# Two quads of seven block products in place of one in chunks 2 to 7 of gate and up

**Profiler page.** One profiled execution on the slowest core, in us unless ns is written; L12 is line 12 of the kernel. 1 busy time (PEld: TensorE's weight loads), 2 busy tenths in 40 slices (PEclk: granted clock), 3 DMA queues, 4 the chain that ended last, 5 costly groups with the idle time before them and its releaser, 6 DMA issues.

```text
span 1896.1 us, 28377 instructions
## 1 busy us (share of the span) xinstructions
PE 1878.8 (99%) x10382; PEld 1602.2 (85%) x10382; DVE 1428.4 (75%) x1601; ACT 980.6 (52%) x1112; POOL 66.9 (4%) x93
## 2 busy tenths in 40 slices
PE   9999999999999999999999999999999999999997
PEld 8888888888888888999999888888888888888886
DVE  5777777777788896677766967677777777688887
ACT  5555555555455553545744534455555555455452
POOL 0000000000000001300131100000000000000000
PEclk9999999999999999999999999999999999999999
DMA  8555566656655584755442067546665555646654
GB/s 304 168 183 177 190 211 213 211 203 217 206 177 189 204 312 118 222 181 150 130 135 91 23 205 261 178 129 213 212 211 188 188 178 198 222 134 222 216 184 188
DMA packets 185375, 357.50 MB, mean 189 GB/s; under 512 B 11328, under 2 KB 23616, under 8 KB 184272
## 3 DMA queue, kind: packets, MB, share of 16 engines
q1 hardware_dynamic: 183600, 347.43, 54.6%
q0 software_dynamic: 1696, 8.99, 1.4%
HBM read 354.28 MB, written 2.10 MB: 188 GB/s over the span
## 4 chain that ended last, share of the span: by engine, by line
PE 95%; DVE 3%; issue 1%; ACT 1%; DMA 0%; POOLq 0%; POOL 0%; DVEq 0%; ACTq 0%
PE acc L628 22%; PE acc L630 21%; PE acc L629 21%; PE acc L652 3%; PE acc L656 3%; PE acc L654 3%; PE acc L1268 3%; PE acc L1266 3%; PE acc L1267 3%; PE tp L1310 1%; PE tp L1312 1%; PE tp L1311 1%; PE tp L1192 1%; PE acc L1310 1%; PE acc L1312 1%; PE acc L1311 1%
## 5 line engine op out<-in xcount | busy, mean ns | idle before, releaser
L1149 DVE TENSOR_TENSOR wlo<-raw,whi 128x1024 fp32r<-128x1024 f32 x248 | 303.3, 1223 | 173.5 <-ACT whi L1142 168.4
L628 PE MATMUL acc<-whi,xT 128*128 128x512 f32 (+2 forms) x1132 | 429.9, 380 | 0.8 <-ACT zab L2095 0.4
L630 PE MATMUL acc<-whi,xT 128*128 128x512 f32 (+2 forms) x1132 | 426.1, 376 | 0.0
L629 PE MATMUL acc<-wlo,xT 128*128 128x512 f32 (+2 forms) x1132 | 425.8, 376 | 0.0
L1142 ACT ACTIVATE whi<-raw 128x1024 fp32r<-128x1024 f32 x248 | 262.9, 1060 | 257.3 <-PE acc L630 159.3
L616 DVE TENSOR_TENSOR wlo<-raw,whi 128x1024 fp32r<-128x1024 f32 (+2 forms) x239 | 277.6, 1169 | 154.3 <-ACT whi L600 152.5
L600 ACT ACTIVATE whi<-raw 128x1024 fp32r<-128x1024 f32 (+2 forms) x239 | 238.0, 1005 | 227.6 <-PE acc L630 159.9
L628 PEld LDWEIGHTS acc<-whi,xT 128*128 128x128 f32 x1132 | 212.6, 188 | 42.4 <-issue 1.7
L630 PEld LDWEIGHTS acc<-whi,xT 128*128 128x128 f32 x1132 | 212.5, 188 | 39.0
L629 PEld LDWEIGHTS acc<-wlo,xT 128*128 128x128 f32 x1132 | 212.7, 188 | 37.8
L628 PE MATMUL acc<-whi,hT 128*128 128x512 f32 x352 | 137.3, 390 | 0.8 <-DVE wlo L616 0.8
(11 more groups left out here) (432 smaller groups left out, 3376.7 us busy)
## 6 DMA issues: line engine op xcount, KB each, us to landing
raw<-in_ffn_w_down_dram SPq DMA_DIRECT2D x176, 512.0 KB, 6.9
raw<-in_ffn_w_up_dram SPq DMA_DIRECT2D x175, 512.0 KB, 8.1
raw<-in_ffn_w_gate_dram SPq DMA_DIRECT2D x174, 512.0 KB, 4.4
raw<-in_w_in_dram SPq DMA_DIRECT2D x48, 512.0 KB, 3.9
raw<-in_w_out_dram SPq DMA_DIRECT2D x32, 512.0 KB, 6.5
raw<-in_w_in_dram SPq DMA_DIRECT2D x32, 260.0 KB, 2.8
raw<-in_w_in_dram SPq DMA_DIRECT2D x16, 456.0 KB, 7.1
raw<-in_w_q_idx_dram SPq DMA_DIRECT2D x8, 512.0 KB, 3.9
```

The source lines that it names most:

```text
L628: pe.matmul(o, hi, w_hi[:, s, k, 0:width], start=first and k == 0, stop=False, skip_group_check=seeded)
L629: pe.matmul(o, hi, w_lo[:, s, k, 0:width], start=False, stop=False, skip_group_check=seeded)
L630: ins = pe.matmul(o, lo, w_hi[:, s, k, 0:width], start=False, stop=last and k == UNIT_KT - 1, skip_group_check=seeded)
L1149: dve.tensor_tensor(lo[:, s], src, hi[:, s].bitcast(F32), ALU.subtract).then_inc(lo_done, 1)
```

**Starting point.**

| | before |
|---|---|
| time, median of 3 | 1897.35 us |
| profiled execution, own time | 1897.86 us |
| its span in the profile | 1896.1 us |
| TensorE matmul busy (PE) | 1878.8 us, 99% |
| VectorE busy (DVE) | 1428.4 us, 75% |
| ScalarE busy (ACT) | 980.6 us, 52% |
| chain that ended last | PE 95%, DVE 3%, issue 1%, ACT 1% |
| granted TensorE clock, mean | 0.998 |

**Computes.**

```python
def swiglu(x, w_gate, w_up, w_down):
    return (jax.nn.silu(x @ w_gate) * (x @ w_up)) @ w_down
...
    h = layer_norm(ALPHA * h + 0.5 * swiglu(h, ffn1_w_gate[l], ffn1_w_up[l], ffn1_w_down[l]), ...)
    mix = hybrid_mixer(h, ...)
    h = layer_norm(ALPHA * h + mix, ...)
    h = layer_norm(ALPHA * h + 0.5 * swiglu(h, ffn2_w_gate[l], ffn2_w_up[l], ffn2_w_down[l]), ...)
```

**Patch.** Chunks 2 to 7 get two quads, units (4, 6) and (5, 7), in place of the one of units 6 and 7; chunks 8 to 10 keep one. Such a chunk has 8 plain units and 14 block products, 22 items where there were 19. The two quads' block products of one kind are added into the same accumulator, so the copies and seeds are as many as before. The weights' sums are T1 to T4 of each quad. P3 of both quads stands first in its chunk, and "times" (gate times up) and U4 (the first up seed), which stood at the chunk's start, come after the low parts of items 0 and 1 of the next chunk. The gate is `Silu` on ScalarE, `gate_part` is gone, and a constant of the down product is 0.5 in place of 0.25.

```diff
-    here = [gate[0], ("P2", 0, 0), gate[1], ("P3", 0, 0), gate[2], ("P4", 0, 0), *gate[3:]]
-    ahead = up[:2]
-    ahead += [("P1", 0, 0), up[2], ("P5", 0, 0), ("P6", 0, 0), up[3], ("P7", 0, 0), *up[4:]]
...
+        (_, b), (_, b2) = quads
+        return ([("P3", 0, 0), ("P3", 1, 0), ("P2", 0, 0), g[0], ("P2", 1, 0), g[1], g[2], ("P4", 0, 0), g[3],
+                 ("P4", 1, 0)],
+                [raws[0], (b, 0, 0), (b2, 0, 0), *raws[1:]], [],
+                {3: [("V", 0, 0)], 4: [("T4", 0, 0)], 5: [("T4", 1, 0)]})
...
+        return ([u[0], u[1], ("P1", 0, 0), ("P1", 1, 0), u[2], ("P5", 0, 0), ("P6", 0, 0), ("P6", 1, 0), u[3],
+                 ("P5", 1, 0), ("P7", 0, 0), ("P7", 1, 0)],
+                [ur[0], ur[1], (a, 0, 1), (a2, 0, 1), ur[2], (a, 1, 1), (a2, 1, 1), (b, 1, 1), (b2, 1, 1), ur[3]],
+                {base + 2: [("T1", 0, 1)], base + 4: [("T2", 0, 1), ("T1", 1, 1)], base + 5: [("T2", 1, 1)],
+                 base + 7: [("T3", 0, 1)], base + 8: [("T3", 1, 1)],
+                 base + 12: [("times", 0, 1)], base + 13: [("U4", 0, 1)]})
...
+    first = make(0, 2, (), slots - len(first.items) % slots)
+    body = make(2, 2, (5, 10), 0)
+    to_one = make(2, 1, (), 0)
...
+    GATE_QUADS = [(4, 6), (5, 7)]
+    LOOP_FROM, LOOP_TO = 2, 7
...
-                if name == "P3":
-                    pe.wait_ge(sem("formed"), in_chunk(f, p, it, "U4"))
+                if name == "P3" and q == 0:
+                    pe.wait_ge(sem("formed"), formed_at(p, it, "U4"))
...
-                act.activation(gated[:], acc0[:], ACT.Tanh, scale=0.5).then_inc(sem("tanh_gate"), 1)
+                for t in range(T):
+                    act.activation(gated[:, t], acc0[:, t], ACT.Silu).then_inc(acc0_free[t], 1)
...
-                for t in range(T):
-                    dve.scalar_tensor_tensor(out=gated[:, t], in0=gated[:, t], scalar=1.0, in1=acc0[:, t],
-                                             op0=ALU.add, op1=ALU.mult).then_inc(acc0_free[t], 1)
...
+            def up_seed(p, it, c, of):
+
+                dve.wait_ge(unit_used, last_done(p, it, "P5", of))
+                dve.wait_ge(sem("sum_act"), copied(p, it, "U2 out", of))
+                dve.wait_ge(acc1_free[0], c + (n1[GU[f]] + of))
+                dve.tensor_tensor(acc1[:, 0], tp[:, 3], gate_sum[0][:, 1], ALU.add).then_inc(sem("formed"), 1)
...
+                if what == "times" and of:
+                    gate_times_up(dve, f, c + 1, st.index(p, it, chunk_of(p).last(1) + 1))
...
                 for i in range(CHUNK_LEAD, n + (LEAD if p == GE[f] else CHUNK_LEAD)):
                     split_lo(dve, p, it, i)
...
-                    if i + 2 < n and plan.items[i + 2][0] in ("P4", "P5", "P6", "P7"):
-                        chunk_add(p, it, plan.items[i + 2][0])
+                    for what, q, of in plan.after.get(i, ()):
+                        event(p, it, c, what, q, of)
```

More of the change, by code:

```diff
@@ L58, with __init__ @@
 class Chunk:
-    def __init__(self, items, raws, slots):
-        self.items, self.raws, self.slots = items, raws, slots
+    def __init__(self, items, raws, skips, first_slot, slots, start, after, quads_here, quads_ahead):
+        self.items, self.raws = items, raws
+        self.slots = [(first_slot + i + sum(i >= k for k in skips)) % slots for i in range(len(items))]
+        self.start, self.after = start, after
+        self.quads_here, self.quads_ahead = quads_here, quads_ahead
     def at(self, what, x=0, c=0):
@@ new lines, in last, with gate_end, events, chunk_plans @@
+    def last(self, kind):
+        return max(i for i, item in enumerate(self.items) if item[0] == "unit" and item[2] == kind)
+    def gate_end(self):
+        own = ("P2", "P4") if self.quads_here else ()
+        return max(i for i, item in enumerate(self.items)
+                   if item[0] in own or (item[0] == "unit" and item[2] == 0))
+    def events(self):
+        return [*self.start, *(e for i in sorted(self.after) for e in self.after[i])]
+def chunk_plans(quads, units, slots, last_slots):
+    def plain(c, n):
+        return [("unit", u, c) for u in range(units) if all(u not in q for q in quads[:n])]
+    def here(n):
+        if n == 0:
+            return plain(0, 0), [(u, 0, 0) for u in range(units)], [("times", 0, 0)], {}
+        g = plain(0, n)
+        raws = [(u, 0, 0) for _, u, _ in g]
+        if n == 1:
+            (_, b), = quads[:1]
+            return ([g[0], ("P2", 0, 0), g[1], ("P3", 0, 0), g[2], ("P4", 0, 0), *g[3:]],
+                    [raws[0], (b, 0, 0), *raws[1:]], [("times", 0, 0), ("U4", 0, 0), ("V", 0, 0)], {3: [("T4", 0, 0)]})
+        (_, b), (_, b2) = quads
[3 more added lines that the diff above has]
+                {3: [("V", 0, 0)], 4: [("T4", 0, 0)], 5: [("T4", 1, 0)]})
+    def ahead(n, ups, base):
+        u, ur = ups, [(u, 1, 0) for _, u, _ in ups]
+        if n == 0:
+            return u, ur, {}
+        a, b = quads[0]
+        if n == 1:
+            return ([u[0], u[1], ("P1", 0, 0), u[2], ("P5", 0, 0), ("P6", 0, 0), u[3], ("P7", 0, 0), *u[4:]],
+                    [ur[0], ur[1], (a, 0, 1), (a, 1, 1), ur[2], (b, 1, 1), *ur[3:]],
+                    {base + 2: [("T1", 0, 1)], base + 3: [("T2", 0, 1)], base + 5: [("T3", 0, 1)]})
+        a2, b2 = quads[1]
+        assert len(u) == 4
+        return ([u[0], u[1], ("P1", 0, 0), ("P1", 1, 0), u[2], ("P5", 0, 0), ("P6", 0, 0), ("P6", 1, 0), u[3],
[4 more added lines that the diff above has]
+                 base + 12: [("times", 0, 1)], base + 13: [("U4", 0, 1)]})
+    def make(n_here, n_ahead, skips, first_slot, n_slots=slots):
+        items, raws, start, after = here(n_here)
+        if n_here:
+            ups = plain(1, n_here)
+        else:
+            ups = plain(1, n_ahead)
+            more = [item for item in plain(1, 0) if item not in ups]
+            items, raws = items + more, raws + [(u, 1, 0) for _, u, _ in more]
+        more, more_raws, later = ahead(n_ahead, ups, len(items))
+        return Chunk(items + more, raws + more_raws, skips, first_slot, n_slots, start, {**after, **later},
+                     n_here, n_ahead)
+    first = make(0, 2, (), 0)
+    first = make(0, 2, (), slots - len(first.items) % slots)
+    body = make(2, 2, (5, 10), 0)
+    assert (len(body.items) + 2) % slots == 0
+    to_one = make(2, 1, (), 0)
+    one = make(1, 1, (), len(to_one.items))
+    one_more = make(1, 1, (), len(to_one.items) + len(one.items))
+    return first, body, to_one, one, one_more, make(1, 0, (), 0, last_slots)
@@ L299, in hybrid_block @@
     B_ITERS = 3 * BW // BANK
[L300 to L304, removed]
+    (F1GU, F1G1, F1GL, F1G7, F1G8, F1G9, F1GE, F1DA, F1DB, WA, WZ, WB, WC, WQI, WUQ, WO,
+     F2GU, F2G1, F2GL, F2G7, F2G8, F2G9, F2GE, F2DA, F2DB) = range(25)
+    GATE_QUADS = [(4, 6), (5, 7)]
+    CHUNKS = chunk_plans(GATE_QUADS, KU, SPLIT_SLOTS + 1, SPLIT_SLOTS)
+    LOOP_FROM, LOOP_TO = 2, 7
+    FIRST_OF = [1, LOOP_FROM, *range(LOOP_TO, GATE_CHUNKS)]
+    ROUNDS = [1, LOOP_TO - LOOP_FROM] + [1] * (GATE_CHUNKS - LOOP_TO)
     CHUNK_LEAD = 3
+    assert len(CHUNKS) == len(FIRST_OF) == len(ROUNDS) == 6
+    PLAN_OF = [None] + [plan for plan, n in zip(CHUNKS, ROUNDS) for _ in range(n)]
     def gate_up_phases(ffn):
[L309 to L318, removed]
+        at, phases = 2 * KU, [Phase(ffn + " gate and up: chunk 0", 1, 2 * KU, BANK, ring_at=0)]
+        for c, plan, n in zip(FIRST_OF, CHUNKS, ROUNDS):
+            assert n == 1 or len(plan.raws) % RAW_SLOTS == 0
+            phases.append(Phase(f"{ffn} gate and up: chunk {c} on", n, len(plan.items), BANK, len(plan.raws), at))
+            at += n * len(plan.raws)
+        assert at % RAW_SLOTS == 0
+        return phases
+    DOWN_RING = 2 * KU + sum(len(plan.raws) * n for plan, n in zip(CHUNKS, ROUNDS))
     def down_phases(ffn):
@@ L521, in split_place @@
                 round, v = divmod(u, n)
[L522 to L528, removed]
+                s, before = chunk_of(p).slots[v], slot_used_before(p, v)
                 free = None if before is None else st.index(p, it, round * n + before + 1)
@@ L539, in split_place @@
                 elif s < SPLIT_SLOTS:
-                    last = [v for v, slot in enumerate(CHUNKS[2].slots) if slot == s][-1]
+                    last = [v for v, slot in enumerate(CHUNKS[-1].slots) if slot == s][-1]
                     free = st.index(GE[f], 0, last + 1)
@@ L573, in chunk_of, with first_chunk_of, chunks_of, same @@
         def chunk_of(p):
-            return {F1G1: CHUNKS[0], F1GL: CHUNKS[1], F1GE: CHUNKS[2],
-                    F2G1: CHUNKS[0], F2GL: CHUNKS[1], F2GE: CHUNKS[2]}.get(p)
+            for gu in (F1GU, F2GU):
+                if gu < p <= gu + len(CHUNKS):
+                    return CHUNKS[p - gu - 1]
+            return None
+        CHUNK_AT = [0, 2 * KU]
+        for plan in PLAN_OF[1:]:
+            CHUNK_AT.append(CHUNK_AT[-1] + len(plan.items))
+        SLOT_USERS = [ring_place(w, 2 * KU, SPLIT_SLOTS) for w in range(2 * KU)]
```

(198 more changed lines are left out.)

153 lines of the change are left out of this document (65 added, 88 removed).

**Outcome.** Run time stayed within half a per cent, up by 0.48%.

The changed kernel takes 1906.02 us (median of 5 runs, 1905.73 to 1908.37) against 1897.35 us before: a ratio of 1.0048, 95% interval 1.0034 to 1.0061, so 8.7 us slower.

What follows compares the result with a forecast made beforehand. The prediction took TensorE, busy 99% of the span, to bound the kernel where the change acts. It summed 1897.35 - 16.3 (removed products) + 21.6 (chunk-end stalls) to about 1902.6 us and predicted 1902 us, range 1888 to 1913 us.

Steps and rivals of the forecast that it cites:

- The saving: Six more quads in each of two feed-forward layers remove 72 products at 0.227 us from TensorE's path: 16.3 us less.
- the full saving: All 16.3 us of removed TensorE products showing in the kernel's time, with no stall added: 1881 us.
- VectorE's cost: In a body chunk VectorE goes to 22 splits and 8 sums, about 37.7 us, which fits TensorE's 40.9 us on average.
- TensorE's share of a chunk: TensorE's work in a body chunk, taken as 180 products at 0.227 us: 40.9 us.
- The chunk's end: P3 waits for the first up seed, about 1.8 us late at each of 12 chunk ends: 21.6 us added.
- the congestion ahead: Before the chunk's end VectorE runs eight low parts and four or five sums without pause; seed about 1.8 us late.
- The step that failed: Over the whole kernel, the only stall counted was P3's wait at 12 chunk ends, 21.6 us.
- The sum: Whole kernel: 1897.35 us less 16.3 us of products plus 21.6 us of stalls at chunk ends, about 1902.6 us.
- The gating: In a body chunk the gating goes from VectorE to ScalarE, leaving VectorE about 37.7 us; no separate size given.
- The way to the other side: VectorE's spare time lets it run ahead, the seed comes in time: 1881 us; faster by over 0.2% had chance 0.22.

**Why the prediction was right in its cause and 4 us short.**

The change makes the kernel 8.7 us slower, 1906.0 us against 1897.4 us, because TensorE waits at 12 chunk ends, about 1.8 us each, for the first up seed, an addition that VectorE makes too late. P3, the block product that now opens a chunk, cannot start without it. These waits cost more than the 16.3 us that the removed products are worth. The forecast was 1902 us, 1888 to 1913 us.

**The saving.** The step was 72 matmuls at 0.227 us, the distance between starts and not the 0.39 us that each is shown to last: 16.3 us. The profile after has 10310 matmuls for 10382. No run shows the full saving alone; with P3 moved two block products later the kernel took 1889.0 us, 8.4 us below the kernel before, with short waits still in it.

**VectorE's cost.** The step priced a 1024-element operation at 1.13 us, again by starts; its shown duration is 1.22 us, and with that the 31 of a chunk would come to 2.8 us more. The trace after has the same spacing (188.77, 189.91, 191.04). In a chunk of 43.9 us VectorE was busy for 38.4 us, close to the 37.7 us forecast (whose terms, 31 x 1.13 and 2 x 1.20, add up to 37.4). The 40.9 us given for TensorE's share of a chunk counted 180 products and not the eight short transposes beside them; the kernel before has these too, so the sum is not touched. The Trainium skill's "Vector Engine (DVE) Microarchitecture Reference", section "Measured stream behaviour on trn2", gives 1.0417 ns a column and about 75 ns an instruction once the queue overlaps, measured there on streams of 32-bit integers: for 1024 columns an estimate of 1.142 us. The trace's 1.135 us agrees within 1%. The Trainium skill's "VectorE: DVE Perf Modes", section on the TRN2 errata, has (N + 151)/0.96 ns for a float32 addition of two tensors, an estimate of 1.224 us at 1024 elements. The 1.22 us that a row here shows agrees. The trace also shows which price belongs where: in a row, operations start 1.13 to 1.14 us apart, but the unit that waited for the low part begun at 185.37 started at 186.64, 1.27 us later.

**The chunk's end.** The step said that after the last up unit (the last plain one of a chunk) TensorE has three block products, 4.1 us, while ScalarE's split and VectorE's low part, gate times up, low part and seed take at least 5.2 us, and that with the congestion ahead the seed is 1.8 us late. Measured: TensorE is idle 18.3/12 = 1.53 us by the modelled ends; add 0.16 us for the overlap of two matmuls (0.39 - 0.23) and 0.10 us for the slower restart, and it is 1.79 us, 21.5 us over 12 ends. That it is the place of the seed and not VectorE's load as such is shown: with the seed one instruction earlier, and nothing else changed, the kernel took 1893.2 us, 12.8 us less; with 2.1 us of VectorE's sums per chunk left out ahead of the chain it took 1900.8 us, only 5.3 us less.

That the 1.8 us was met so closely is in part luck. Of the 0.7 us by which it exceeds 5.2 - 4.1 = 1.1 us, the forecast named only the congestion ahead of the chain. With those sums left out P3 still started 1.51 us late in place of 1.72 us, so the congestion is worth about 0.2 us. The rest is in hand-overs and the restart, which the step did not name: ScalarE's split starts 0.20 us after the first of the three block products (189.73 and 189.53), P3 starts 0.13 us after the seed ends (195.34 and 195.21), and 0.10 us goes in the restart.

**The step that failed.** The sum had no other wait than the one at P3. The stalls cost 1906.0 - 1897.35 + 16.3 = 25.0 us, not 21.6 us. Most of the rest sits at the last up unit itself: in 10 loop chunks TensorE waits there for a low part, 0.18 us by starts and 0.1 us and a little more in the restart, about 3 us in all. With the 21.5 us at P3 that makes 24.5 of the 25.0 us. The forecast had said that VectorE works through the sums without a pause just ahead of the chunk's end, and did not follow that into the unit's own low part. With the sums for P7 cut to 8 elements this wait was gone.

**The gating.** The prediction counted it only as work taken from VectorE. Put alone into the kernel before it made 1898.1 us, a ratio whose interval is 0.9994 to 1.0013: no difference that can be told.

**The way to the other side.** VectorE running ahead, 1881 us, did not come about. VectorE does have 5.5 us to spare in a chunk, but most of it in the middle, where it waits for ScalarE's splits (2.85 us ahead of the low part at 212.63). At the chunk's end its timeline has no idle time, and ScalarE's split for P3 cannot start before the last up unit frees its slot, so the chain cannot start earlier.

**What to carry to other kernels.**

When a change takes work from the bound engine and gives some to a helper, the averages (here VectorE was busy for 38.4 us in a chunk of 43.9 us) do not decide: list, in the helper's own order, what stands between the last thing it must wait for and the first thing that the bound engine wants, and hold it against what the bound engine still has to do. Price such runs by the distance between starts. The remedy is a matter of order, too: one instruction moved in the helper's queue turned 8.7 us of loss into 4.1 us of gain, and the consumer placed two products later turned it into 8.4 us of gain.

**What the runs showed of the hardware that was not expected.**

After a stop, this kernel's matmul stream does not resume at its pace: the first two starts are 0.33 or 0.34 us apart in place of 0.227 us, after a stop of 1.7 us (195.34 and 195.67), of 0.2 us (186.64 and 186.98) and, with the seed one place earlier, of 0.6 us (192.71 and 193.04), with the granted clock of each run at 0.998. If all 22 stops of the changed kernel are like the two read here, that is an estimated 2 us. The weight loads at the longer stop hint at the reason:

```profile
193.16 0.19 PEld L1364 LDWEIGHTS acc<-chunk_hi,sumX 128*128 128x128 f32 x1
195.33 0.19 PEld L1361 LDWEIGHTS acc<-whi,sumX 128*128 128x128 f32 x1 [1.98 <-DVE wlo L1245]
```

Before the stop a load starts 0.23 us ahead of its matmul (193.16 for the one at 193.39); after it the load starts with the matmul (195.33 and 195.34), and that matmul is shown with 0.49 us in place of 0.39 us. That the load, no longer hidden, costs the 0.1 us was not tested.
